# Neighbourhood attention: scores in quarters of the array, and the weights' scaling shared by VectorE and GpSimd

## The diff under test

The scores of two rows (an even and the next odd one) of one pair of heads are made together by four matmuls, each with 64 features and 64 queries: each uses one quarter of the array. The odd row's two heads lie swapped on the partitions, so it uses a second bias table with its halves swapped, which two more transfers load. The tile of queries and ScalarE's two copies into it go; the scale is put into the copy that writes the projected queries. The odd rows' weights are multiplied by VectorE, the even rows' by GpSimd. The transposed weights are copied over the weights themselves instead of into tiles of their own.

```diff
+                [k.at(f"n_bias{j}", at, P, PAIRS, (2 * KH - 1) * W) for j, at in enumerate((N_AT + 16 * KB, U_AT + 96 * KB))],
...
-    sy.dma_start(near.bias[:, :, :], bias_rows).then_inc(*d.bias_got.up().inc)
+    sy.dma_start(near.bias[0][:, :, :], bias_rows).then_inc(*d.bias_got.up().inc)
     for lo, n, src in ((0, NT, near.val_even[W:P, 0:NT, :]), (W, NT - 1, near.val_even[0:W, 1:NT, :])):
         sy.dma_start(near.val_odd[lo:lo + W, 0:n, :], src).then_inc(*d.val_odd_got.up().inc)
+    for way in gla_s:
+        sy.wait_ge(*way.sums_made(NT))
+    for lo in (0, W):
+        sy.dma_start(near.bias[1][W - lo:P - lo, :, :], bias_rows[lo:lo + W, :, :]).then_inc(*d.bias_turned_got.up().inc)
...
 def neighbourhood(k, d, b):
     k.nc.vector.wait_ge(*d.bias_got(1))
+    k.nc.vector.wait_ge(*d.bias_turned_got(2))
...
+NEAR_ORDER = tuple(n for p in range(PAIRS) for n in (p, PAIRS + p))
+def near_start(n):
+    return pause(2 * (n % PAIRS) + n // PAIRS)
+def near_head(n, h):
+    side = h if n < PAIRS else 1 - h
+    return slice(h * W, (h + 1) * W), slice(side * W, (side + 1) * W)
...
 def near_scalar(k, s, b, n):
-        a.activation(q2[0:W, 0:W], b.qkT[0:W, p, at], ACT.Copy, scale=NAD ** -0.5).then_inc(*k.A.up().inc)
-        a.activation(q2[W:P, W:P], b.qkT[W:P, p, at], ACT.Copy, scale=NAD ** -0.5).then_inc(*s.q_ready.up().inc)
...
 def near_vector(k, s, b, n):
-        v.wait_ge(*s.scored(u + 1))
+        v.wait_ge(*s.scored(u // 2 + 1))
...
-        v.reciprocal(st[:, 2:3], st[:, 1:2]).then_inc(*s.sum_inverse.up().inc)
+        m = s.sum_inverse.up()
+        v.reciprocal(st[:, 2:3], st[:, 1:2]).then_inc(*m.inc)
+        if n >= PAIRS:
+            v.wait_ge(*m)
+            v.tensor_scalar(sc[:, :], sc[:, :], st[:, 2:3], None, ALU.mult).then_inc(*s.odd_weights_ready.up().inc)
...
-        v.tensor_copy(b.pT[n][:, :], k.bank[n][:, :]).then_inc(*s.pT_out.up().inc)
+        v.tensor_copy(sc[:, :], k.bank[n][:, :]).then_inc(*s.pT_out.up().inc)
...
+def near_scores_tensor(k, s, b, p):
+    pe = k.nc.tensor
+    yield from pause(2 * p)
+    for r in range(ROWS // 2):
+        yield from pause(2)
+        if r:
+            pe.wait_ge(*s.mix_out(NSETS * (r - 1) + 2 * p + 2))
+        for h in range(2):
+            for n in (p, PAIRS + p):
+                i = 2 * r + n // PAIRS
+                lo, _ = near_window(i)
+                features, queries = near_head(n, h)
+                t = pe.matmul(k.bank[n][queries, :], b.qkT[features, p, i * W:(i + 1) * W], b.qkT[features, PAIRS + p, lo * W:(lo + KH) * W], start=True, stop=True)
+        t.then_inc(*s.scored.up().inc)
+        yield from pause(6)
...
-        pe.matmul(bank[:, :], b.q2[n][:, :], b.qkT[:, PAIRS + p, lo * W:(lo + KH) * W], start=True, stop=True).then_inc(*s.scored.up().inc)
```

More of the change, by code:

```diff
@@ L3069 @@
 NEAR_RATE = 1.8
-Near = namedtuple("Near", "qkT val_even val_odd bias q2 sc pT st")
+Near = namedtuple("Near", "qkT val_even val_odd bias sc st")
 def gla_tile(k, n):
@@ L3083, in gla @@
     s = [k.on(GLA, way="_fwd"), k.on(GLA, way="_bwd")]
-    d = k.on("unit_made unit_out", "wv_got wqk_0 wqk_1 val_odd_got bias_got", way="_near")
+    d = k.on("unit_made unit_out", "wv_got wqk_0 wqk_1 val_odd_got bias_got bias_turned_got", way="_near")
     b = [gla_tile(k, n) for n in range(2)]
@@ L3087, in gla @@
     wv, wqk = k.at("w_nv", U_AT + 64 * KB, P, NK, BANK), [k.at(f"w_nqk{n}", A_AT + 8 * n * KB, P, NK, 2 * P) for n in range(2)]
-    near_loads(k, mix_s, d, wv, wqk, near, bias_rows)
+    near_loads(k, mix_s, s, d, wv, wqk, near, bias_rows)
     for n in range(2):
@@ L3104, in gla @@
     interleave(*(gla_gpsimd(k, s[n], b[n], mix_b.qkvr, n) for n in two))
-    near_ready(k, decay_s, near)
     k.meet()
@@ L3114, in near_areas, with near_loads @@
     return Near(k.at("n_qkT", U_AT + 48 * KB, P, 2 * PAIRS, T), k.at("n_val_even", U_AT + 80 * KB, P, NT, BANK), k.at("n_val_odd", N_AT, P, NT, BANK),
-                k.at("n_bias", N_AT + 16 * KB, P, PAIRS, (2 * KH - 1) * W), n_sets("q2", EARLY_AT, NSETS, P), n_sets("sc", U_AT + 96 * KB, NSETS, KH * W),
-                n_sets("pT", U_AT + 112 * KB, NSETS, KH * W), n_sets("st", EARLY_AT + 4 * KB, NSETS, 8))
+                [k.at(f"n_bias{j}", at, P, PAIRS, (2 * KH - 1) * W) for j, at in enumerate((N_AT + 16 * KB, U_AT + 96 * KB))],
+                n_sets("sc", U_AT + 112 * KB, NSETS, KH * W), n_sets("st", EARLY_AT + 4 * KB, NSETS, 8))
 def near_unit_of(u):
     return (u, None, None) if u < NT else (None, (u - NT) // 2, (u - NT) % 2)
-def near_loads(k, mix_s, d, wv, wqk, near, bias_rows):
+def near_loads(k, mix_s, gla_s, d, wv, wqk, near, bias_rows):
     sy, io = k.nc.sync, k.io
@@ L3172, in near_units_scalar @@
         dst = near.val_even[:, m, :] if m is not None else near.qkT[:, c, h * BANK:(h + 1) * BANK]
[L3173 to L3181, removed]
+        a.activation(dst, k.bank[6 + u % 2][:, :], ACT.Copy, scale=NAD ** -0.5 if m is None and c < PAIRS else 1.0).then_inc(*d.unit_out.up().inc)
 def gla_halves(n):
@@ L3402, in neighbourhood @@
     k.nc.vector.wait_ge(*d.bias_got(1))
[L3403 to L3407, removed]
+    k.nc.vector.wait_ge(*d.bias_turned_got(2))
+    s = k.on("scored neg_max exp_ready sum_inverse weights_ready odd_weights_ready rows_turned pT_out av_made mix_out")
+    interleave(*(near_scalar(k, s, b, n) for n in NEAR_ORDER))
+    interleave(*(near_vector(k, s, b, n) for n in NEAR_ORDER))
+    interleave(*(near_gpsimd(k, s, b, n) for n in range(PAIRS)))
+    interleave(*(near_values_tensor(k, s, d, b, n) for n in NEAR_ORDER), *(near_scores_tensor(k, s, b, p) for p in range(PAIRS)))
     k.meet()
     k.retire(s + d)
+NEAR_ORDER = tuple(n for p in range(PAIRS) for n in (p, PAIRS + p))
+def near_start(n):
+    return pause(2 * (n % PAIRS) + n // PAIRS)
 def near_rows(n):
-    return [(r * NSETS + n, 2 * r + n // PAIRS, n % PAIRS) for r in range(ROWS // 2)]
+    return [(NSETS * r + NEAR_ORDER.index(n), 2 * r + n // PAIRS, n % PAIRS) for r in range(ROWS // 2)]
 def near_window(i):
@@ L3420, in near_window @@
     return lo, lo - i + KH - 1
+def near_head(n, h):
+    side = h if n < PAIRS else 1 - h
+    return slice(h * W, (h + 1) * W), slice(side * W, (side + 1) * W)
 def near_scalar(k, s, b, n):
-    a, q2, sc, st = k.nc.scalar, b.q2[n], b.sc[n], b.st[n]
-    yield from pause(n)
+    a, sc, st = k.nc.scalar, b.sc[n], b.st[n]
+    yield from near_start(n)
     for u, i, p in near_rows(n):
-        at = slice(i * W, (i + 1) * W)
-        if u >= NSETS:
-            a.wait_ge(*s.scored(u - NSETS + 1))
-        a.activation(q2[0:W, 0:W], b.qkT[0:W, p, at], ACT.Copy, scale=NAD ** -0.5).then_inc(*k.A.up().inc)
-        a.activation(q2[W:P, W:P], b.qkT[W:P, p, at], ACT.Copy, scale=NAD ** -0.5).then_inc(*s.q_ready.up().inc)
-        yield from pause(3)
+        yield from pause(4)
@@ L3434, in near_scalar @@
         a.wait_ge(*s.neg_max(u + 1))
         a.activation(sc[:, :], sc[:, :], ACT.Exp, scale=-1.0, bias=st[:, 0:1], accum_out=st[:, 1:2]).then_inc(*s.exp_ready.up().inc)
-        yield from pause(5)
+        yield from pause(4)
         a.wait_ge(*s.av_made(u + 1))
-        a.activation(b.qkT[0:W, p, at], k.bank[n][0:W, 0:W], ACT.Copy).then_inc(*k.A.up().inc)
-        a.activation(b.qkT[W:P, p, at], k.bank[n][W:P, W:P], ACT.Copy).then_inc(*s.mix_out.up().inc)
+        for h in range(2):
+            values, queries = near_head(n, h)
+            m = s.mix_out.up() if h else k.A.up()
+            a.activation(b.qkT[values, p, i * W:(i + 1) * W], k.bank[n][values, queries], ACT.Copy).then_inc(*m.inc)
@@ L3442, in near_vector @@
 def near_vector(k, s, b, n):
     v, sc, st = k.nc.vector, b.sc[n], b.st[n]
-    yield from pause(n)
+    yield from near_start(n)
     for u, i, p in near_rows(n):
         _, dr = near_window(i)
-        yield from pause(2)
-        v.wait_ge(*s.scored(u + 1))
+        yield from pause(3)
+        v.wait_ge(*s.scored(u // 2 + 1))
         if u >= NSETS:
-            v.wait_ge(*s.rows_turned(u - NSETS + 1))
-        v.tensor_tensor_reduce(sc[:, :], k.bank[n][:, :], b.bias[:, p, dr * W:(dr + KH) * W], -1.0, -NEG, ALU.add, ALU.min, st[:, 0:1]).then_inc(*s.neg_max.up().inc)
+            v.wait_ge(*s.av_made(u - NSETS + 1))
+        v.tensor_tensor_reduce(sc[:, :], k.bank[n][:, :], b.bias[n // PAIRS][:, p, dr * W:(dr + KH) * W], -1.0, -NEG, ALU.add, ALU.min, st[:, 0:1]).then_inc(*s.neg_max.up().inc)
@@ L3453, in near_vector @@
         yield from pause(2)
         v.wait_ge(*s.exp_ready(u + 1))
-        v.reciprocal(st[:, 2:3], st[:, 1:2]).then_inc(*s.sum_inverse.up().inc)
+        m = s.sum_inverse.up()
[3 more added lines that the diff above has]
+            v.tensor_scalar(sc[:, :], sc[:, :], st[:, 2:3], None, ALU.mult).then_inc(*s.odd_weights_ready.up().inc)
         yield from pause(2)
         v.wait_ge(*s.rows_turned(u + 1))
-        if u >= NSETS:
-            v.wait_ge(*s.av_made(u - NSETS + 1))
@@ L3460, in near_vector @@
```

(27 more changed lines are left out.)

## What the kernel has to compute

```python
def neighbourhood_attention(q, k, v, rpb):
    # (B, heads, 16 rows, 64 columns, 64 features)
    row_start = jnp.clip(rows - KH // 2, 0, R - KH)
    row_idx = row_start[:, None] + jnp.arange(KH)[None, :]
    scores = jnp.einsum('bhrqd,bhrikd->bhrqik', qg, kg[:, :, row_idx]) * (dh ** -0.5)
    scores = jnp.where(in_win, scores + bias, -jnp.inf)
    p = jax.nn.softmax(scores.reshape(B, H, R, W, KH * W), axis=-1)
    out = jnp.einsum('bhrqik,bhrikd->bhrqd', p, vg[:, :, row_idx])
```

## Baseline

| what | value |
|---|---|
| time, median of 3 runs (lowest to highest) | 3050.95 us (3050.57 to 3057.44) |
| profiled execution, its time / its span | 3060.26 us / 3058.5 us |
| neighbourhood stage, first score matmul to first matmul of the next stage | 2019.75 to 2164.63 us |
| first bias addition of VectorE (L3452) | 2021.99 us |
| GpSimd's multiply (L3472), each of 64 | 1562 ns |
| VectorE multiply in SBUF, 128x512 by a scalar, elsewhere (L808, 2 of them) | 428 ns |
| VectorE multiply of the same shape in the convolution (L1485, 2 of them) | 1196 ns |
| granted TensorE clock, 2019 to 2029 us / 2029 to 2165 us | 0.80 / 1.00 of full speed |

### Its profile

One profiled execution on the slowest core, in us unless ns is written; L12 is line 12 of the kernel. 1 busy time (PEld: TensorE's weight loads), 2 busy tenths in 40 slices (PEclk: granted clock), 3 DMA queues, 4 the chain that ended last, 5 costly groups with the idle time before them and its releaser, 6 DMA issues.

```text
span 3058.5 us, 30798 instructions
## 1 busy us (share of the span) xinstructions
PE 2889.4 (94%) x12002; PEld 1718.3 (56%) x12002; DVE 1169.8 (38%) x1999; ACT 629.4 (21%) x1351; POOL 724.3 (24%) x552
## 2 busy tenths in 40 slices
PE   7999998888988999999879999999999999999998
PEld 5886544888446666666534455557544444444443
DVE  6715766566122111111143135456543314133142
ACT  4001232222221222211222211157230000000001
POOL 3213556543111000000021000146521122111220
PEclk9999999999998999999989999999999999999999
DMA  8734494000237999999661100030201101111001
GB/s 265 224 54 52 96 228 136 1 28 29 107 143 282 397 424 428 426 426 395 250 231 55 56 0 15 14 107 1 90 31 52 55 28 41 42 55 47 36 28 55
DMA packets 180120, 415.12 MB, mean 136 GB/s; under 512 B 30644, under 2 KB 103796, under 8 KB 170872
## 3 DMA queue, kind: packets, MB, share of 16 engines
q1 hardware_dynamic: 163545, 370.52, 34.2%
q10 hardware_dynamic: 10512, 25.69, 2.7%
q0 software_dynamic: 5904, 16.78, 1.5%
HBM read 372.33 MB, written 59.88 MB: 141 GB/s over the span
## 4 chain that ended last, share of the span: by engine, by line
PE 86%; DVE 6%; DMA 3%; issue 2%; ACT 1%; POOL 1%; SPq 0%; ACTq 0%; POOLq 0%; DVEq 0%
PE bank L3788 27%; PE bank L2554 9%; PE bank L2557 8%; PE bank L2984 5%; PE bank L1266 4%; PE bank L748 4%; PE bank L1946 4%; PE bank L3158 3%; PE bank L232 3%; PE bank L3497 2%; PE bank L3156 2%; PE bank L883 2%; PE bank L3487 2%; PE bank L1844 1%; PE bank L1841 1%
## 5 line engine op out<-in xcount | busy, mean ns | idle before, releaser
L3788 PE MATMUL bank<-w_ff,uT 128*128 128x512 f32 x640 | 276.0, 592 | 0.0
L3788 PE MATMUL bank<-hT,w_ff 128*128 128x512 f32 x512 | 225.1, 598 | 4.3 <-DVE hT L3591 4.3
L3788 PEld LDWEIGHTS bank<-w_ff,uT 128*128 128x128 f32 x640 | 121.7, 190 | 153.0 <-issue 153.0
L3911 DVE TENSOR_TENSOR x_out<-x_out,bank 128x512 f32<-128x512 f32 x140 | 94.5, 685 | 291.7 <-PE bank L3788 291.6
L2554 PE MATMUL bank<-e_w,e_xsT 128*128 128x256 f32 x832 | 184.4, 383 | 1.6 <-DVE e_xsT L2640 1.6
L2557 PE MATMUL bank<-e_w,e_xsT 128*64 128x256 f32 x1408 | 161.0, 389 | 17.1 <-issue 16.9
L2554 PEld LDWEIGHTS bank<-e_w,e_xsT 128*128 128x128 f32 x832 | 158.3, 191 | 32.5 <-issue 11.3
L2984 PE MATMUL bank<-w_gla,nT 128*128 128x512 f32 x384 | 167.5, 596 | 3.0 <-DMA w_gla<-in_w_in 1.7
L3788 PEld LDWEIGHTS bank<-hT,w_ff 128*128 128x128 f32 x512 | 97.9, 192 | 126.7 <-issue 126.7
L3788 PE MATMUL bank<-h_sum,w_ff 128*128 128x512 f32 x384 | 166.1, 592 | 0.0
L2557 PEld LDWEIGHTS bank<-e_w,e_xsT 128*64 128x64 f32 x1408 | 114.3, 140 | 67.5 <-issue 28.6
(11 more groups left out here) (534 smaller groups left out, 4883.9 us busy)
## 6 DMA issues: line engine op xcount, KB each, us to landing
e_w<-in_w SPq DMA_DIRECT2D x108, 2048.0 KB, 22.2
w_ff<-in_w_ff SPq DMA_DIRECT2D x32, 1024.0 KB, 5.2
y_rows<-zero SPq DMA_DIRECT2D x8, 3008.0 KB, 20.7
wa_rest<-in_w_ada SPq DMA_DIRECT2D x32, 512.0 KB, 5.7
y_rows<-e_y ACTq DMA_DIRECT2D x24, 512.0 KB, 9.1
wa<-in_w_ada SPq DMA_DIRECT2D x16, 512.0 KB, 10.9
w_qkv<-in_w_in SPq DMA_DIRECT2D x24, 256.0 KB
w_gla<-in_w_in SPq DMA_DIRECT2D x3, 2048.0 KB, 21.2
```

Source lines behind the costliest of these rows:

```text
L3788: t = pe.matmul(bank[:, :], still, moving, start=step in (0, 1, 3) and f == 0, stop=f == 3, skip_group_check=True)
L3911: v.tensor_tensor(dst, dst, k.bank[4 * ((ph + step) % 2) + g][:, :], ALU.add).then_inc(*s.added.up().inc)
```

## A guess before measuring

TensorE was taken to bound the changed stage. Quarter scores save 18 us there, the late second bias table costs 13 us, net about 6 us less: 3045 us, between 3033 and 3064.

## On the chip

The kernel needs nearly the same time, 0.42% more.

With the change the kernel takes 3065.74 us (median of 7 runs, 3062.34 to 3071.81), the kernel before in the same comparison 3056.64 us (3048.31 to 3057.75). The ratio is 1.0042, with a 95% interval of 1.0027 to 1.0056: slower by 8 to 17 us.

The account below looks back on a forecast made before the run.

Parts of the forecast that it names:

- 18 us won in the stage: Changed stage: at 3.8 us a pair it takes 122 us instead of 140, 18 saved.
- 13 us lost to the late table: Start of the stage: VectorE's first bias addition moves from 2022 to about 2035 us, nearly all in front of the stage.
- the pace: Changed stage: a pair of units takes 3.8 us with stalls, where TensorE's pair took 4.37 before.
- about 5 us later still: Second bias table, 1920 KB: lands about 5 us after the queued transfers ahead, which land 9.0 and 17.3 us after issue.
- the four quarters run side by side: Score matmuls: four quarter matmuls take 1.06 us a pair, replacing two full ones of 1.72 us.
- The counter-case: Score matmuls: only two quarters run together, TensorE's pair 4.5 us, about 3066 us; no own chance, slower by over 0.3% 0.25.
- TensorE's pair costs 3.72 us: TensorE in the changed stage: 1.06 + 0.88 + 1.78 = 3.72 us a pair instead of 4.37.
- The 0.2 us per group: Half-array matmuls of the stage before: running side by side costs some 0.2 us per group, included in the 1.06 us.
- VectorE and TensorE come out level: Changed stage: VectorE's pair about 3.7 us, TensorE's 3.72; with stalls between them 3.8 us a pair.
- the division of the multiply matters: VectorE in the changed stage: one multiply of 0.43 us counted in its pair of about 3.7 us.

## Looking back

### Why the prediction was wrong

The main cause of the measured outcome is the load of the second bias table. With the change the kernel took 3065.74 us against 3056.64 before; with the two transfers of that table issued 23 us earlier, and nothing else changed, it took 3047.73 us, below the kernel before (3059.86 us in that comparison, ratio 0.9959, 0.9941 to 0.9977). As the change has it, the table stands on the SyncE queue behind the first table and the shifted values, VectorE's first bias addition waits for it, and it comes 21.5 us after the stage's first score matmul instead of 2.2. Nothing can be done meanwhile, since the eight PSUM banks are full of scores 3.7 us into the stage. The stage lost 19.3 us there and won 6.8 us later.

The forecast was 18 us won in the stage and 13 us lost to the late table. Of the 17.5 us between forecast and measurement 11 lie in what was won and 6 in the late table. So the step that failed most is the pace: 3.8 us a pair of units were forecast, and it took 4.12. The second is the landing of the table.

- *That the table comes late, and that the delay falls almost wholly on the stage:* right in mechanism, wrong in size. The forecast was 13 us, 19.3 were measured. The term that was mis-sized is the "about 5 us later still" for the table behind the values, for which the forecast named no row: it took 10 us. 5 us is near the time of one transfer of 1920 KB to 128 partitions; the change makes two transfers of 64 partitions each. With one transfer at the same place the table landed 4.5 us after the values and the stage took 152.6 us instead of 157.4. The Trainium skill, in "SBUF — State Buffer", sections "Door 1: The DMA port swizzle" and "Can I just issue two DMAs to hit both halves?", says that a transfer to 64 partitions reaches only half of the ports and that two such transfers do not add up to one wide one; these times agree. That the first addition came at 2035 us, the very time forecast, is chance: in the profiled execution the queue's first table was issued 5.5 us earlier than in the kernel before (2006.44 for 2011.96 us), which makes up for the 5 us too few.
- *That the four quarters run side by side and a pair's scores cost 1.06 us:* right, 1.02 us. The counter-case, in which only two run at a time, did not happen. It was priced at about 3066 us, which is what was measured, but by chance: its mechanism is absent. Nor does its own sum give that time: 1.72 + 0.2 + 0.88 + 1.78 is 4.58 us a pair and not 4.5, and with the late start some 3070 us.
- *That TensorE's pair costs 3.72 us:* too low. With the multiplies left out, on top of the earlier load, TensorE never paused and a pair still took 3.90 us. The step left out a pause behind each group of quarter matmuls: the matmuls that follow them take 0.15 to 0.2 us longer than elsewhere, and the first load of their weights starts only with them, where in the kernel before it ran 0.43 us ahead. The 0.2 us per group that the forecast read from the half-array matmuls of the stage before was taken as part of the group; here the group itself takes 0.16 us more than the 0.86 of one full matmul, and what follows it 0.2 us on top. The Trainium skill's "TensorEngine Tiling (Array Packing)", section "Key Properties", says that a change of the tiling mode drains the engine. The 0.2 us fit that, but no run here shows that it is their cause.
- *That VectorE and TensorE come out level, at 3.8 us a pair with stalls, 18 us saved in the stage:* wrong. A pair takes 4.12 us, so that 64 units gain 0.13 us each, 8 us, of which 6.8 are left in the stage. VectorE is not the limit (43.5 us busy of 55). What is left over TensorE's 3.90 is waiting for the multiplies: left out, they gave back 0.86 us in each round of eight units.
- *That the division of the multiply matters:* the forecast gave it no value of its own but counted its 0.43 us on VectorE. It measured 0.54 us on average. With GpSimd multiplying for all rows, on top of the earlier load, a round of eight units took 16.57 us against 16.48 and TensorE was busy just as long. So what the kernel with the earlier load gains is the quarter scores' doing: the kernel before left TensorE no pause (55.00 of 55 us busy), and of TensorE's work only the scores were changed. The quarter scores were not tried alone.

The stage gained 7 us behind its first bias addition where 18 were forecast. The pace explains 10 of these 11 us: 2.06 us a unit instead of 1.9, in 64 units.

The trace of the kernel before already held the pause that the forecast left out. In its chain of waits (start us, us, what) four records of L3158 take 1.72 us, and 1.91 us right behind half-array matmuls (L3358). Eight records of L3371, in shape like the value products that take 0.89 us, take 1.09 us behind the half-array matmuls (L3368) from which the forecast took its 1.06:

```profile
1989.72 1.72 PE bank L3158 x4
1991.44 0.65 PE bank L3358 x8
1992.10 1.91 PE bank L3158 x4
...
2002.20 1.06 PE bank L3368 x8
2003.27 1.09 PE bank L3371 x8
```

How much of TensorE's pause lies in switching the array and how much in the loading of the next weights was not tried apart.

The forecast's 3045 us counted from 3050.95 us, the median of three runs of the kernel before; over seven runs it took 3056.64.

### What to carry to other kernels

A table that a new scheme needs is part of its cost: look at what stands ahead of it on its queue and at what waits for it first, and issue it as soon as its place is free. Reckon with what a split of a load costs: here two 64-partition halves took 10 us where one wide load took 4.5. When small matmuls are packed side by side in the array, count the pause behind each group too, and look for it in rows that the kernel already has: here a group saved 0.70 us by its own durations, and TensorE's pair became only 0.47 us shorter, 3.90 for 4.37.

### What the runs showed of the hardware

Four float32 matmuls of 64 x 64 with 512 columns, one in each quarter of the array, take 1.02 us together, where a full one takes 0.86. Quarters that lie on different rows of the array wrote different partitions of the same PSUM bank and still ran together. Behind the same transfers, 1920 KB from HBM landed in 4.5 us as one transfer to 128 partitions and in 10 us as two to 64.

VectorE's multiply of 128 x 512 in SBUF took 0.49 us where it ran clear of GpSimd's multiply (16 of 32 in the kernel after). Where it started in the last 0.43 us of one, it took 0.50 to 0.70 us and ended 0.28 us after it, in all 14 cases. The two that started earlier in one (at 2037.58 and 2165.37 us, 0.54 and 0.73 us after GpSimd) took 0.49 us all the same. What makes this difference is not shown. Below, from the timeline of the kernel after, one of the 0.70 us:

```profile
2116.11 1.56 POOL L3484 TENSOR_SCALAR n_sc<-n_sc,n_st 128x512 f32<-128x512 f32 x1 [3.67 <-DVE n_st L3466]
...
2117.25 0.70 DVE L3469 TENSOR_SCALAR n_sc<-n_sc,n_st 128x512 f32<-128x512 f32 x1
```
